# Retention in 512-token steps across heads, norm weights in the angle tables with VectorE's rotation products, and mask transposes behind the next pair's first index products

### Which function is being tuned?

```python
def rmsnorm(x, g):
    return (x * lax.rsqrt(jnp.mean(x * x, axis=-1, keepdims=True) + EPS)) * g

def rope(x, pos):                      # rotary over the last dimension
    half = x.shape[-1] // 2
    ang = pos[..., None] * ROPE_THETA ** (-jnp.arange(half) / half)
    x1, x2 = x[..., :half], x[..., half:]
    return concat([x1 * cos(ang) - x2 * sin(ang), x2 * cos(ang) + x1 * sin(ang)])

def retention(h, w_in, out_gain, w_out, pos):      # 4 heads, dk 256, dv 512, chunks of 128
    q, k, v, g = split(h @ w_in)
    q, k = rope(q), rope(k) * DK ** -0.5
    # per chunk: o = (q k^T * decay) v + (q * q_decay) state
    #            state = state * chunk_decay + (k * k_decay)^T v
    return (rmsnorm(o, out_gain) * silu(g)) @ w_out

def sparse_attention(h, w_in, q_gain, k_gain, kidx_gain, w_out, pos):
    q, k, v, qi, ki, wi = split(h @ w_in)          # 8 x 128, 2 x 128, 2 x 128, 8 x 64, 64, 8
    q, k = rope(rmsnorm(q, q_gain)), rope(rmsnorm(k, k_gain))
    qi, ki = rope(qi), rope(rmsnorm(ki, kidx_gain))
    # score[t, s] = sum over index heads of relu(qi . ki) * wi; the 256 best causal keys are kept
    # softmax(q . k / sqrt(128)) over the kept keys, times v
    return out @ w_out

for layer in (retention, sparse_attention):
    x = x + layer(rmsnorm(x, attn_norm))
    x = x + square(relu(rmsnorm(x, mlp_norm) @ w_up)) @ w_down     # d_ff 4096
```

### What was edited?

The build of the order is changed for the retention, for the projection of the sparse attention and for its masks; the buffers are placed anew to allow it. In the retention, startup and heads become one sequence of 16 steps of 512 tokens: `s` is a step of one head and four chunks, its chunk units are merged with the query and key projections of a later step and, for the first steps, with what is left of the normalization. The output weights `rwo` are loaded at chunk 2 of the last head (`lrw`) instead of after it, the first tiles of `og` and `x` are loaded within it, the input tiles have four buffers in place of three, and the constants and the first weights are issued behind the first four tiles of `x`.

```diff
+    for s in range(-1, len(steps)):
+        rest = []
+        for t in range(4 * s + 10, min(4 * s + 14, NT + 2)):
+            if s < 3:
+                rest += (norm[t] if t < NT else []) + [("nT", 0, t - 2)]
+        ...
+        work = chunk[s] if s >= 0 else []
+        if 0 <= s < 4:
+            out += work[:2] + [("kt",) + steps[s]]
+            work = work[2:]
+        if made < len(steps):
+            beside = make(s + (2 if s < 3 else 3))
+        else:
+            beside = [("kt",) + steps[-1]] if s == len(steps) - 2 else []
+        out += merge(work, beside, rest, price=startup if s < 3 else cost)
...
+            if c == 2 and 1 <= h < RH - 1:
+                u.append(("lv", h + 1))
+            if (h, c) == (RH - 1, 2):
+                u.append(("lrw",))
+            if (h, c) == (RH - 1, 10):
+                u += [("lro",), ("og", 0), ("xo", 0), ("og", 1), ("xo", 1)]
...
-            elif kind == "lro":
-                pool.wait_ge(*o_g.at(RH - 1, NT - 1))
+            elif kind == "lrw":
+                pool.wait_ge(*o_p.at(RH - 2, NT - 1))
                 pool.dma_start(out=rwo[:], ...).then_inc(*rwoin.up())
...
             if kind == "rload":
+                sp.dma_start(out=xb0[0][:], in_=rows(dram["x"], 0)).then_inc(*x0in[0].up())
+                ...
+                for t in range(1, 4):
+                    sp.dma_start(out=xb0[t][:], in_=rows(dram["x"], t)).then_inc(*x0in[t].up())
```

```diff
-                pool.tensor_tensor(out=tv[0], in0=x1, in1=cb, op=ALU.mult).then_inc(*rp_p.up())
-                pool.tensor_tensor(out=tv[1], in0=x2, in1=sb_, op=ALU.mult).then_inc(*rp_p.up())
-                pool.tensor_tensor(out=tv[2], in0=x2, in1=cb, op=ALU.mult).then_inc(*rp_p.up())
-                pool.tensor_tensor(out=tv[3], in0=x1, in1=sb_, op=ALU.mult).then_inc(*rp_p.up())
-                ...
-                for h in range(nh):
-                    ins = dve.scalar_tensor_tensor(out=raw[m % 3][...], in0=bank[...], scalar=st[...], in1=g[:], ...)
+                x1, x2 = halves(pf[BANK["dP", half, c, t]], u[1:])
+                tv, tb = products(u[1:]), tables_of(u[1:])
+                dve.tensor_tensor(out=tv[0], in0=x1, in1=tb[0], op=ALU.mult)
+                dve.tensor_tensor(out=tv[1], in0=x2, in1=tb[1], op=ALU.mult).then_inc(*dp_x.up())
+                dve.tensor_tensor(out=tv[2], in0=x2, in1=tb[2], op=ALU.mult)
+                dve.tensor_tensor(out=tv[3], in0=x1, in1=tb[3], op=ALU.mult).then_inc(*dp_x.up())
...
+                pool.wait_ge(*dp_x.at(*u[1:], 0))
+                pool.tensor_tensor(out=y1, in0=tv[0], in1=tv[1], op=ALU.subtract)
+                pool.wait_ge(*dp_x.at(*u[1:], 1))
+                pool.tensor_tensor(out=y2, in0=tv[2], in1=tv[3], op=ALU.add).then_inc(*rp_p.up())
...
+                for h in range(2 if c == 4 else nh):
+                    ins = act.activation(out=qkr[m % 2][...], in_=raw[m % 2][...], func=AF.Copy, scale=st[...])
+                ins.then_inc(*dp_n.up())
```

```diff
     for i in range(n + 2):
-        out += merge(search[i - 1] if 1 <= i <= n else [], score_[i] if i < n else [], read[i - 2] if i >= 2 else [])
+        ahead = score_[i] if i < n else []
+        if i >= 2:
+            out += ahead[:6] + [("bf", u[1]) for u in mask[i - 2]]
+            ahead = ahead[6:]
+        out += merge(search[i - 1] if 1 <= i <= n else [], ahead, read[i - 2] if i >= 2 else [])
```

More of the change, by code:

```diff
@@ L42 @@
 CH_ORDER = [3, 4, 2, 0, 1]
+GAINED = [(g, f, i) for g in "ikq" for f, i in (("c", 0), ("s", 1), ("c", 1), ("s", 0))]
+GAIN_OF = {4: "i", 2: "k", 0: "q", 1: "q"}
 WIN_AT = {3: 0, 2: 1, 0: 0, 1: 1, 4: 2}
@@ L59, in cost, with startup, merge @@
         return 1.0 + 0.13 * (u[1] + 1)
-    return {"up": 1.7, "dn": 1.7, "oT": 1.5, "oM": 3.4, "nT": 0.5, "dt": 1.2, "dP": 1.8, "dR": 0.8, "dT": 0.4,
-            "v": 1.7, "g": 1.7, "s": 0.3, "st": 0.6, "o": 1.0, "qk": 1.7, "kt": 0.9, "bp": 4.0, "bf": 3.0, "L": 0.6, "P": 0.6, "ev": 1.5, "op": 2.2}.get(kind, 0.0)
-def merge(*streams, lead=1.0):
+    return {"up": 1.7, "dn": 1.7, "oT": 1.5, "oM": 3.4, "nT": 0.5, "dt": 1.2, "dg": 1.6, "dP": 1.8, "dR": 0.6, "dT": 0.3,
+            "v": 1.7, "g": 1.7, "s": 0.3, "st": 0.6, "o": 1.0, "qk": 1.3, "rope": 0.8, "kt": 0.9, "bp": 4.0, "bm": 2.0, "bf": 1.5, "L": 0.6, "P": 0.6, "ev": 1.5, "op": 2.2}.get(kind, 0.0)
+def startup(u):
+    return {"n": 2.0, "rt": 0.2}.get(u[0], cost(u))
+def merge(*streams, lead=1.0, price=cost):
     streams = [s for s in streams if s]
-    total = [sum(cost(u) for u in s) or 1.0 for s in streams]
+    total = [sum(price(u) for u in s) or 1.0 for s in streams]
     total[-1] *= lead
@@ L80, in merge @@
         out.append(u)
-        done[best] += cost(u)
+        done[best] += price(u)
         at[best] += 1
@@ L90, in qk, with chunks, pre @@
         return u
[L92 to L99, removed]
+    def chunks():
+        def pre(n):
+            h, c = divmod(n, NT)
+            u = [("v", h, c), ("g", h, c), ("s", h, c), ("st", h, c)]
+            if c == 2 and 1 <= h < RH - 1:
[4 more added lines that the diff above has]
+                u += [("lro",), ("og", 0), ("xo", 0), ("og", 1), ("xo", 1)]
+            return u
+        u = [[] for _ in range(4 * RH)]
+        for n in range(NT * RH):
+            if n == 0:
+                u[0] += pre(0)
+            if n + 1 < NT * RH:
+                u[(n + 1 if n in (3, 7, 11) else n) // 4] += pre(n + 1)
+            u[n // 4].append(("o",) + divmod(n, NT))
         return u
@@ L117, in work_retention @@
[L117 to L124, removed]
+    out = [("rload",)]
+    norm = {t: [("n", 0, t)] + tables(t // 4)[t % 4 * 4:t % 4 * 4 + 4] for t in range(NT)}
+    for t in range(6):
+        out += norm[t][:1] + {0: [("pload",)], 1: [("lq", 0)], 2: [("cload",)], 3: [("lv", 0)]}.get(t, [])
+        out += norm[t][1:] + ([("nT", 0, t - 2)] if t >= 2 else [])
@@ new lines, in work_retention, with make @@
+    steps = [(h, tb) for h in range(RH) for tb in range(4)]
+    chunk = chunks()
+    made = 0
+    def make(upto):
+        nonlocal made
+        u = []
+        while made < min(upto, len(steps)):
+            h, tb = steps[made]
+            new = qk(h, tb)
+            if made >= 5:
+                new.insert(4, ("kt",) + steps[made - 1])
+            u += new
+            if tb == 3 and h + 2 < RH:
+                u.append(("lq", h + 2))
+            made += 1
+        return u
+    for s in range(-1, len(steps)):
[3 more added lines that the diff above has]
+                rest += (norm[t] if t < NT else []) + [("nT", 0, t - 2)]
+        if s == 2:
+            rest += [("lq", 1), ("lv", 1)]
+        work = chunk[s] if s >= 0 else []
[7 more added lines that the diff above has]
+        out += merge(work, beside, rest, price=startup if s < 3 else cost)
@@ L146, in work_ret_out @@
             u.append(("oT", t + 1))
+        if t + 2 < NT:
+            u.append(("og", t + 2))
+        if t + 1 in tiles and t >= HT + 1:
+            u.append(("xo", t + 1))
+        if t + 2 < HT + 2:
+            u.append(("xo", t + 2))
         u += [("oM", t, 0), ("oM", t, 1)]
@@ L181, in work_tables @@
 def work_tables():
-    return [("dtl",)] + [("dt", f, i) for f in ("sa", "ca", "si", "ci") for i in range(8)] + [("dts",)]
+    return [("dtl",)] + [("dt", f, i) for f in ("sa", "ca", "si", "ci") for i in range(8)] + [("dts",)] + [
+        ("dg",) + u for u in GAINED] + [("tl", 0)]
 def work_project(half):
@@ L188, in work_project @@
     units = [(half, c, t) for c in CH_ORDER for t in tiles]
-    out = [("tl", half)]
-    for i in range(len(units) + 3):
+    out = [("tq", half)]
+    for i in range(len(units) + 4):
         if i < len(units):
@@ L195, in work_project @@
                 out.append(("wl", half, 0 if c == 4 else 1))
[L196 to L199, removed]
+        for kind, lag in (("dN", 3), ("dT", 2), ("dR", 1), ("dS", 2), ("dT", 4)):
+            if 0 <= i - lag < len(units):
+                u = units[i - lag]
+                if kind in ("dP", "dR") or (kind == "dT" and (lag == 2) == (u[1] == 3)) or (
+                        kind in ("dN", "dS") and u[1] != 3):
+                    out.append((kind,) + u)
     return out
@@ L209, in select @@
     def select(qt):
-        return [("bp", qt)] + ([("bi", qt, k) for k in range(NBIS)] if qt >= 2 else []) + [("bf", qt)]
+        return [("bp", qt)] + ([("bi", qt, k) for k in range(NBIS)] if qt >= 2 else []) + [("bm", qt)]
     def attend(qt):
@@ L396, in build @@
[L396 to L410, removed]
+    qT2 = [sb("qT2%d" % i, (120.5, 81.5)[i], [2, S], BF16) for i in range(2)]
+    kT2 = [sb("kT2%d" % i, (128.5, 152.5)[i], [2, S], BF16) for i in range(2)]
@@ new lines, in build @@
+    ktm = [sb("ktm%d" % i, (136.5, 196.5)[i], [NT, RDK], BF16) for i in range(2)]
+    Tst = sb("Tst", 160.5, [2, RDV], F32)
+    Sbf = [sb("Sbf%d" % i, 164.5 + 2 * i, [2, RDV], BF16) for i in range(2)]
```

(88 more changed lines are left out.)

244 lines of the change are left out of this document (125 added, 119 removed).

### Where does the old version spend its time?

The page is one execution under the profiler, slowest core; times in us unless marked ns, Lnnn a source line. Parts: engine busy times, 40 slices in busy tenths (PEclk is TensorE's granted clock), DMA queues, the critical chain, the costliest instruction groups (busy, mean ns, idle before and its releaser), DMA issues.

```text
span 2730.6 us, 37608 instructions; the slowest of 8 cores (2708.4 to 2730.6 us)
## 1 busy us (share of the span) xinstructions
PE 2166.2 (79%) x10152; PEld 942.6 (35%) x10152; DVE 1109.6 (41%) x1998; ACT 1162.3 (43%) x2193; POOL 1069.6 (39%) x1448
## 2 busy tenths in 40 slices
PE   1469797992899997586788986766677788898999
PEld 0234343441444443242233442322222223344444
DVE  3535353441212244045566241347756566313122
ACT  2324343451332123243767633434665676753111
POOL 1234444441032242697532225994442341203332
PEclk9689898996999998897899998886888899999999
DMA  7150402007635455631325276301121123227543
GB/s 159 54 66 21 62 20 45 18 26 148 147 53 112 100 85 129 140 47 16 47 31 93 32 172 166 47 8 24 16 32 16 16 47 63 31 49 226 84 73 87
DMA packets 134569, 191.83 MB, mean 70 GB/s; under 512 B 10592, under 2 KB 109792, under 8 KB 134112
## 3 DMA queue, kind: packets, MB, share of 16 engines
q0 software_dynamic: 97744, 96.77, 24.4%
q1 hardware_dynamic: 36624, 92.66, 10.3%
HBM read 246.85 MB, written 39.32 MB: 105 GB/s over the span
## 4 chain that ended last, share of the span: by engine, by line
PE 56%; issue 12%; POOL 9%; ACT 9%; DVE 8%; DMA 4%; SPq 1%; DVEq 0%; ACTq 0%; POOLq 0%
PE pf L878 13%; PE pf L890 13%; PE pf L815 7%; PE pf L866 4%; PE pf L794 4%; PE pf L937 2%; ACT nmask L1142 2%; PE pf L947 2%; PE pf L939 2%; DMA rwo<-ret_w_out 2%; PE pf L949 2%; PE pf L922 2%; POOL rt L1552 1%; POOL rt L1549 1%; PE pf L958 1%
## 5 line engine op out<-in xcount | busy, mean ns | idle before, releaser
L890 PE MATMUL pf<-wdn,uT 128*128 128x512 bf16 x2048 | 504.8, 401 | 6.0 <-POOL uT L1517 6.0
L878 PE MATMUL pf<-hT,wup 128*128 128x512 bf16 x2048 | 494.1, 395 | 0.5 <-ACT rl L1059 0.5
L1517 POOL TENSOR_TENSOR uT<-rl 128x512 bf16<-128x512 f32 x256 | 270.0, 1055 | 477.2 <-ACT rl L1059 475.5
L1283 DVE TENSOR_TENSOR xacc<-xacc,pf 128x512 f32<-128x512 f32 x256 | 175.4, 686 | 389.8 <-PE pf L890 389.5
L1059 ACT ACTIVATE rl<-pf 128x512 f32<-128x512 f32 x256 | 151.9, 593 | 346.9 <-PE pf L878 344.0
L890 PEld LDWEIGHTS pf<-wdn,uT 128*128 128x128 bf16 x2048 | 204.5, 102 | 269.3 <-issue 61.5
L878 PEld LDWEIGHTS pf<-hT,wup 128*128 128x128 bf16 x2048 | 202.8, 101 | 253.6 <-issue 39.1
L1164 ACT ACTIVATE ebuf<-pf 128x512 bf16<-128x512 f32 x272 | 157.6, 594 | 107.6 <-PE pf L939 104.1
L1447 POOL TENSOR_SCALAR nst<-nst 128x1 f32<-128x1 f32 x64 | 14.9, 233 | 393.0 <-ACT hb L993 392.2
L922 PE MATMUL pf<-kiT,qiT 64*128 64x512 bf16 (+3 forms) x320 | 105.6, 387 | 69.4 <-DVE score L1337 36.6
L1337 DVE SCALAR_TENSOR_TENSOR score<-pf,wall,score 128x512 f32<-128x512 f32 (+3 forms) x160 | 107.0, 669 | 130.9 <-ACT pf L1124 128.6
(11 more groups left out here) (169 smaller groups left out, 3376.8 us busy)
## 6 DMA issues: line engine op xcount, KB each, us to landing
wup<-mlp_w_up POOLq DMA_DIRECT2D x32, 1024.0 KB, 8.8
wdn<-mlp_w_down POOLq DMA_DIRECT2D x32, 1024.0 KB, 8.5
xacc<-xs SPq DMA_DIRECT2D x24, 512.0 KB, 11.0
xb<-x SPq DMA_DIRECT2D x16, 512.0 KB, 3.8
og<-ogs SPq DMA_DIRECT2D x64, 128.0 KB, 1.8
ogb<-og SPq DMA_DIRECT2D x16, 512.0 KB, 7.0
xs<-xacc SPq DMA_DIRECT2D x16, 512.0 KB, 3.7
win<-dsa_w_in POOLq DMA_DIRECT2D x8, 1024.0 KB, 11.6
```

What stands on the lines that cost most here:

```text
L878: ins = pe.matmul(out=bank[:], lhsT=wup[j // 4][:, k, j % 4 * 128:(j % 4 + 1) * 128], rhs=hTh[2 * l][half][:, k, tb * 512:(tb + 1) * 512], ...
L890: ins = pe.matmul(out=bank[:], lhsT=uT[:, j, tl * 128:(tl + 1) * 128], rhs=wdn[part][:, j, :], start=(j == 0), stop=(j == NJ - 1))
L1283: dve.tensor_tensor(out=xacc[:, tl, sl], in0=xacc[:, tl, sl], in1=pf[BANK[u]][:], op=ALU.add).then_inc(*dn_a.up())
L1517: pool.tensor_tensor(out=uT[:, j, tb * 512:(tb + 1) * 512], in0=r[:], in1=r[:], op=ALU.mult).then_inc(*up_q.up())
```

### How fast was the old version?

| | |
|---|---|
| time, median of 3 runs | 2747.51 us (2745.18 to 2749.69) |
| the profiled execution's time | 2732.18 us |
| its span on the slowest core | 2730.6 us |
| PE / PEld busy | 2166.2 us (79%) / 942.6 us (35%) |
| DVE / ACT / POOL busy | 1109.6 us (41%) / 1162.3 us (43%) / 1069.6 us (39%) |
| mean granted TensorE clock, every core | 0.907 to 0.909 |

### Faster or slower?

Change in run time: -7.1%.

The changed kernel takes 2547.64 us (median; the lowest run 2537.43 us), the kernel before in the same comparison 2746.35 us. The ratio is 0.9293, with a 95% interval of 0.9247 to 0.9339: about 7% faster, some 195 us. Ratios and comparisons here leave out runs in which one die was disturbed.

What follows compares the result with a forecast made beforehand. TensorE was taken to bound the kernel wherever it is fed, leaving its idle time and low clock to win. Retention 105, projection 55 and masks 22 sum to 182 us off 2747.5: about 2565 us, range 2495 to 2640.

Steps and rivals of the forecast that it cites:

- The first tile: Retention start: the chain waits 19.0 us for the first tile of x; loading it ahead of constants and weights gains 15 us.
- The output weights: Retention end: the chain waits 46.8 us for the output weights; loading them under the last head gains 45 us.
- Filled startup: Retention startup, TensorE busy 31.7 of 69 us at clock 0.70: chunks of head 0 fill part, about 25 us.
- smoothed seams: Retention head changes, 15 of 68 us idle: the steps smooth three seams, about 7 us each, 20 in all.
- The projection: Projection stages, bound by GpSimd: six of its operations per unit become two, returning 55 of 75 us of transpose waits.
- The masks: Mask transposes wait 25.9 + 20.1 us for threshold and mask; six index products ahead of them cover perhaps 22 us.
- The twelve table products: On GpSimd, with their stores, beside an MLP that TensorE bounds: claimed to cost nothing visible.
- The way to a slower kernel: Finer interleaving makes VectorE's and ScalarE's in-order queues wait on each other: stalls over 200 us, some 2770 us; slower 0.03.

### Why was the prediction right, and where it was wrong?

The kernel went from 2746.35 to 2547.64 us, ratio 0.9293; 2565 us was forecast, range 2495 to 2640. The main cause of the gain is idle time of TensorE that is gone (172 of the 185.4 us by which the slowest core's span shrank), and the greatest part lies in the retention: its first output product starts 118.7 us earlier. A chain of four kernels splits that up (the one before; one whose retention has only the loads moved; one whose retention has the new prices too; the changed one), and in another sequence a part could have another size: the earlier load of x gives 17, the earlier loads of the output weights and of the first tiles behind them 47, new prices in the merge 40, the new order of steps 15 us. The projection stages and their neighbours give 57 us, the masks 30 us, and 15 us are lost in the MLP stretch ahead of the projection; another 4 us come between the first output and the first MLP product. The sum of these, 195, is the shift of the last MLP product.

- **The first tile, 15 us: right.** The step was that the first tile of x comes ahead of constants and weights. With the old order of heads and the loads moved, the first value product started at 141.1 us instead of 158.2: 17.1 us. The size is in part luck: ScalarE began the first norm 26 us earlier (at 6.6 instead of 32.8 us, medians of eight cores), and then stood for 12.2 us (core 5) for VectorE's steps of the sine table.
- **The output weights, 45 us: right, but not the weights alone.** From the last value product to the first output product it took 53.7 us before and about 6 us with early loads, 47.5 us less. With the weights alone loaded late again the kernel ended 37.0 us later; the transfer itself took 46.8 us in the kernel before and 35.9 us in that run. In the kernel before TensorE waited there 24.9 us for the first tiles of the retention's output and then 22.1 us for the weights, and these tiles are loaded early now as well. That they account for the other 10.5 us is not shown, as no run loads them late alone.
- **Filled startup 25 us and smoothed seams 20 us: right in sum only, by luck, and wrong in cause.** The sum, 45, stands against 55 measured. But the order of steps, which was to bring all of it, brought 15.4 us: with the order of before put back alone, the first output product started at 576.3 us instead of 560.9. The other 39.7 us (measured in the order of before) came from two numbers in the cost table by which the streams are interleaved, which I had passed over: the query and key projections priced 1.3 instead of 1.7 and the rotation 0.8 instead of 0. With these put back as well, the stretch of the heads took 468.5 us, as before (467.7), and TensorE again waited 34.9 us instead of 10.3 for VectorE's rotation products. Which of the two numbers does it was not tested. I had read the idle 15 of 68 us in the stretch behind a change of heads (273 to 341 us) as a seam. The wait of the seam itself is 4.4 us, for the key transpose; 9.6 us are three waits for rotation products. The long ones, 4.0 to 4.6 us each, stand behind a change of heads: from 205 to 273 us, with projections under way too, TensorE was busy for 65.1 of 68 us. The key transposes' waits, 13.5 us over three changes of heads, stayed with the old order and the new prices, and fell to 5.8 us with the new order, apart from one of 8.4 us in the startup. So the steps do smooth the seams, by less than the 20 us forecast.
- **The projection, 55 us: right.** The step was that GpSimd's six operations per unit bound the stages and that TensorE gets back 55 of the 75 us for which its transposes waited for them. On core 5 that wait fell from 74.7 to 17.4 us, and waits for ScalarE's eviction of the query transposes, 0.7 us before, came to 17.1 us, as forecast. From the first projection product to the last MLP product the kernel took 1623.5 us before and 1566.5 us with only the masks put back: 57.0 us. GpSimd was the bound: with four more of its operations in each unit and nothing else changed, the stages took 160.3 and 142.3 us instead of 125.9 and 104.5, GpSimd was busy 60 of 60 us, and the end came 88.1 us later. The product of 128 x 256 elements takes 0.71 us on GpSimd and 0.415 us on VectorE straight from PSUM, so the move is cheap for VectorE. The Trainium skill, page "GPSIMD Engine Reference", section "Engine selection", says that two-input elementwise operations are about twice as slow on GpSimd as on VectorE; the trace agrees in direction, with a ratio of 1.7 here. Not all that the stages gained was kept. They became 23.8 and 36.5 us shorter, and the stretch behind the first another 14 us, but the attention of half 1, without the new masks, became 21 us longer (454.8 against 434.1 us). That a shorter projection leaves more of the merged MLP to be done beside the attention would explain it; no run isolates this.
- **The masks, 22 us: right, a little small.** The step was that six index products ahead of the mask's transposes cover part of their waits for threshold and mask; these fell from 46.0 to 17.2 us (core 5). With the transposes put back the end came 29.3 us later, almost all in half 1, where the bisection is longest and the transposes waited up to 7.9 us for one threshold.
- **The twelve table products cost nothing: wrong.** I looked at TensorE's share of that stretch and not at the queue in which the products stand. They come on GpSimd between the small operations of the eight norms ahead of the projection, and the stretch grew from 333 to 348 us. In it the trace shows GpSimd idle for 10.19 us for the store of a narrow table, then three large products of 2.3 us each; the first norm, which ScalarE had handed over at 927.6 us, was taken up at 933.6 us, and more products stand between the following norms. TensorE's wait for the norms is 32.8 us against 20.7 us before (medians of eight cores). With the products moved ahead of the norms it fell to 18.3 us, but ScalarE's queue stood at the tables' sines, TensorE lost 10.5 us there in one wait, and the kernel ended only 1.5 us earlier. So 12 of the 15 us are a longer wait for the norms, in whose path the products stand; that the products cost the other 3 us too, and what they would cost at their best place, is open, since no run leaves them out.
- **The way to a slower kernel, in-order queues that wait on each other: seen only in small.** The forecast for that case was new stalls of over 200 us. In the retention TensorE waited (core 5) 5.7 us for the state update and 6.9 us for the masked scores of a chunk, waits that the kernel before did not have.

### What carries over to other kernels?

Where streams are interleaved by assumed costs, the costs are part of the kernel: a unit that occupies another engine and holds a bank has a price even if TensorE has nothing to do in it, and two numbers in that table (39.7 us) were worth more than the rewriting of the order (15.4 us). Before work is called free because it stands beside a stage that another engine bounds, look at which in-order queue it stands in and what short, urgent operations share that queue. A stage that gets shorter within a merge can make its neighbour longer, so a gain is to be read from the end, not from the stage.

### What did the runs show of the hardware that was not expected?

Stores of narrow tables were slow for their size. These rows are the DMA issues from 900 to 980 us of the changed kernel, core 1 (KB each, median us to landing):

```profile
tab_kc<-dg SPq DMA_DIRECT2D x2, 512.0 KB, 3.3
tab_ks<-dg SPq DMA_DIRECT2D x2, 512.0 KB, 4.6
...
tab_ic<-dg SPq DMA_DIRECT2D x2, 256.0 KB, 8.7
...
tab_is<-dg SPq DMA_DIRECT2D x2, 256.0 KB, 10.1
tab_c<-ft_ci SPq DMA_DIRECT2D x1, 256.0 KB, 3.8
```

and this one is from 870 to 1020 us:

```profile
tab_s<-ft_si SPq DMA_DIRECT2D x1, 256.0 KB, 7.1
```

The narrow tables are read out of a buffer of twice their width, so each piece is 32 numbers, 128 bytes. Half the bytes take two to three times as long as the wide tables, and `tab_c` and `tab_s`, of the same 256 KB but in one run per partition, take 3.8 and 7.1 us. The page counts 19264 packets under 512 bytes after and 10592 before. The fifth product needed a buffer whose store was under way, and GpSimd waited with it (timeline of GpSimd, same core; the last row is a small operation of the first norm):

```profile
926.60 2.36 POOL L1672 TENSOR_TENSOR dg<-ft_ca,gk 128x1024 f32<-128x1024 f32 x1 [10.19 <-DMA tab_is<-dg]
...
933.63 0.22 POOL L1563 TENSOR_SCALAR nst<-nst 128x1 f32<-128x1 f32 x1
```

The Trainium skill, page "DMA: Bandwidth & Descriptors", section "Specifications", gives 512 bytes as the least transfer for line rate; the landing times here agree with it in direction, though other transfers, such as a load of MLP weights, ran beside them, and no run stores the narrow tables from a buffer of their own width.
